# Split weight buffers assigned by a table, the next stage's first weights loaded and split during the last blocks, and GpSimd held until the norms are done

**Profile.** The page is one execution under the profiler, slowest core; times in us unless marked ns, Lnnn a source line. Parts: engine busy times, 40 slices in busy tenths (PEclk is TensorE's granted clock), DMA queues, the critical chain, the costliest instruction groups (busy, mean ns, idle before and its releaser), DMA issues.

```text
span 1897.2 us, 24286 instructions
## 1 busy us (share of the span) xinstructions
PE 1692.5 (89%) x9444; PEld 1071.0 (56%) x9444; DVE 878.2 (46%) x1175; ACT 441.0 (23%) x679; POOL 363.7 (19%) x119
## 2 busy tenths in 40 slices
PE   6989889999889999786899999999986989799776
PEld 2863579999589999664733444334332433344222
DVE  5767579988549988676321221221121212122012
ACT  3324544443334443454200000000000000000001
POOL 1632035553245553553000000000000000000000
PEclk8998989999999999898799999999998989899988
DMA  8623358886338877443599999999999999999994
GB/s 326 238 88 105 118 211 279 285 282 233 137 141 280 286 277 242 150 178 111 231 403 422 421 422 421 421 422 421 420 421 421 421 421 420 421 415 418 422 421 196
DMA packets 100607, 586.61 MB, mean 309 GB/s; under 512 B 12225, under 2 KB 13505, under 8 KB 45153
## 3 DMA queue, kind: packets, MB, share of 16 engines
q1 hardware_dynamic: 100512, 585.35, 79.1%
HBM read 584.26 MB, written 1.05 MB: 309 GB/s over the span
## 4 chain that ended last, share of the span: by engine, by line
PE 57%; DVE 19%; DMA 16%; issue 4%; SPq 3%; ACT 2%; DVEq 0%; ACTq 0%
PE psum L1032 21%; PE psum L1048 10%; DVE accl L1617 7%; DMA araw<-ada_dram 7%; DMA mraw<-dn_dram 4%; PE psum L611 3%; PE psum L1008 3%; PE psum L612 3%; PE psum L613 3%; SPq L398 2%; DMA mraw<-gu_dram 2%; PE psum L1061 2%; DVE accl L1616 2%; DMA mlast<-gu_dram 1%; DVE work L1672 1%
## 5 line engine op out<-in xcount | busy, mean ns | idle before, releaser
L1552 POOL TENSOR_TENSOR wl<-raw,wh 128x1024 fp32r<-128x1024 f32 (+1 forms) x100 | 353.9, 3549 | 510.5 <-ACT wh L1160 291.1
L1032 PE MATMUL psum<-mraw,xsat 128*64 128x512 f32 (+2 forms) x1648 | 413.6, 640 | 40.0 <-DMA mraw<-gu_dram 26.5
L1032 PEld LDWEIGHTS psum<-mraw,xsat 128*64 128x64 f32 (+2 forms) x1648 | 137.3, 143 | 271.5 <-issue 270.5
L1048 PE MATMUL psum<-mraw,xsat 128*64 128x512 f32 (+2 forms) x848 | 208.1, 636 | 12.7 <-DMA mraw<-dn_dram 9.9
L793 PE MATMUL psum<-ah,wh 128*128 128x256 f32 x704 | 203.8, 289 | 15.6 <-DVE al L1676 11.0
L794 PE MATMUL psum<-al,wh 128*128 128x256 f32 x704 | 201.9, 287 | 0.0
L795 PE MATMUL psum<-ah,wl 128*128 128x256 f32 x704 | 201.7, 287 | 0.0
L611 PE MATMUL psum<-ah,wh 128*128 128x256 f32 (+1 forms) x440 | 136.0, 309 | 32.6 <-DVE al L1676 9.5
L1032 PE MATMUL psum<-mlast,xsat 128*64 128x512 f32 (+2 forms) x400 | 146.3, 653 | 16.6 <-DMA mraw<-gu_dram 16.6
L793 PEld LDWEIGHTS psum<-ah,wh 128*128 128x128 f32 x704 | 137.5, 195 | 17.4 <-issue 11.5
L2190 DVE TENSOR_TENSOR oacc<-psum,oacc 128x512 f32<-128x512 f32 x60 | 38.7, 686 | 222.8 <-PE psum L1061 222.8
(11 more groups left out here) (354 smaller groups left out, 2548.0 us busy)
## 6 DMA issues: line engine op xcount, KB each, us to landing
mraw<-gu_dram SPq DMA_DIRECT2D x206, 1024.0 KB, 20.2
mraw<-dn_dram SPq DMA_DIRECT2D x106, 1024.0 KB, 25.5
araw<-ada_dram SPq DMA_DIRECT2D x128, 512.0 KB, 4.5
mlast<-gu_dram SPq DMA_DIRECT2D x50, 1024.0 KB, 21.4
raw<-ffa_dram SPq DMA_DIRECT2D x44, 1024.0 KB, 7.4
raw<-blk_dram SPq DMA_DIRECT2D x56, 512.0 KB, 3.4
raw<-ffb_dram SPq DMA_DIRECT2D x44, 512.0 KB, 5.6
mlast<-dn_dram SPq DMA_DIRECT2D x22, 1024.0 KB, 26.4
```

Source lines behind the costliest of these rows:

```text
L1032: last = mm(ps[4 + n][a * w:(a + 1) * w, :], xs[:, k * P + a * w:k * P + (a + 1) * w], slots[slot][:, i * 2 * D + n * 512:i * 2 * D + (n + ...
L1048: last = mm(ps[n][a * w:(a + 1) * w, :], at[:, k * P + a * w:k * P + (a + 1) * w], slots[slot][:, i * D + n * 512:i * D + (n + 1) * 512], ...
L1552: sub = lambda o, a, b: nc.gpsimd.tensor_tensor(o, a, b.bitcast(F32), ALU.subtract)
```

**Old kernel.**

- Time, median of 3: 1897.08 us
- Profiled execution, own time: 1898.97 us
- Its span: 1897.2 us
- Granted TensorE clock, mean: 0.941
- PE busy: 1692.5 us (89%)
- DVE, ACT, POOL busy: 878.2, 441.0, 363.7 us
- PE busy in the first feed-forward, 284 to 450 us: 159.17 of 166.00 us, 284 GB/s loaded
- One norm step on DVE (L1672), most of them: 0.40 us
- Loads, median us to landing: modulation chunk 4.5, part A 7.4, part B 5.6, block 3.4

**Computes.**

```python
# first block, layer 0: latent attention and a short convolution; layer 1: a 2D Fourier mixer
h = rmsnorm(x, norm1_g[i]) * (1 + sc1) + sh1          # sc1, sh1, g1, ...: c @ ada_w[i], 6 x 1024 columns
x = x + g1 * mixer(h)                                  # layer 0 ends in @ w_o, layer 1 in @ w_fourier
h = rmsnorm(x, norm2_g[i]) * (1 + sc2) + sh2
x = x + g2 * ((silu(h @ w1) * (h @ w3)) @ w2)          # hidden width 2816
# second block: h @ w_in, window attention beside a gated linear recurrence, merged @ w_out,
# a router over 32 experts (4 for each token), the experts, a last norm
```

**Patch.** Split buffers come from the table `SPLIT`, so that feed-forward part A of tiles 0 and 1 can be written to buffers 0 to 3 while the last blocks use 4 and 5; raw blocks get a second place (`RAW`) behind the feed-forward parts. The first parts of each feed-forward are loaded earlier, ahead of modulation chunks 28 to 47 in the first layer, and split between the last blocks. The first three blocks behind each feed-forward are split at its end. GpSimd waits for a norm to be done before it splits further blocks.

```diff
+SPLIT = [b % 6 for b in range(B_O)] + [0, 1, 4, 5, 2, 3, 4, 5] * 2 + [0, 1, 4, 5, 2, 3] * 2 + [0, 1] + [4, 3, 5, 2, 0, 1, 5, 2]
+SPLIT_BEFORE = [max([k + 1 for k in range(b) if SPLIT[k] == SPLIT[b]], default=0) for b in range(NB)]
+RAW = [(5120 if B_O + NRAW <= b < B_2 + NRAW else 0) + (b % NRAW) * D for b in range(NB)]
...
# SyncE
-            for b in range(B_O + NRAW, B_O + NSPLIT):
-                blk(b)
             ada(26)
             ada(27)
-            for b in range(B_O + NSPLIT, B_F):
+            sp.wait_ge(s_v, 4)
+            for b in range(B_O + NRAW, B_F):
                 blk(b)
-            for n in range(28, 48):
-                ada(n)
...
+            def ffn_first(l):
+                if l == 0:
+                    sp.wait_ge(s_lo, B_O + 2)
+                else:
+                    sp.wait_ge(s_flo, NF)
+                    sp.wait_ge(s_fblo, NF)
+                ffn_a(l, 0, ffna_d[l, 0])
+                ffn_b(l, 0, ffnb_d[l, 0])
+                if l == 0:
+                    sp.wait_ge(s_lo, B_O + NRAW)
+                ffn_a(l, 1, ffna_d[l, 1])
...
+            ffn_first(0)
+            for n in range(28, 48):
+                ada(n)
             ffn(0)
-            for b in range(B_F, B_2):
+            for b in range(B_F + NRAW, B_2 - 2):
+                blk(b)
+            ffn_first(1)
+            for b in range(B_2 - 2, B_2):
                 blk(b)
             ffn(1)
...
# ScalarE, and the same order on GpSimd
+            def last_blocks(l, end):
+                act.wait_ge(s_blk, end - 6)
+                ffn_hi(l, 0, 16)
+                block_hi(end - 2)
+                block_hi(end - 1)
+                act.wait_ge(s_blk, end - 2)
+                ffn_hi(l, 1, 16)
...
# ScalarE, end of ffn(l)
+                next_block = B_F if l == 0 else B_2
+                act.wait_ge(s_fgu, (l + 1) * NF - 1)
+                block_hi(next_block)
+                block_hi(next_block + 1)
+                act.wait_ge(s_fdn, (l + 1) * NF)
+                block_hi(next_block + 2)
...
# GpSimd
-            for b in range(B_F):
+            for b in range(B_F - 2):
                 block_lo(b)
+            last_blocks(0, B_F)
             ffn(0)
-            for b in range(B_F, B_2):
+            for b in range(B_F, B_F + NRAW):
                 block_lo(b)
+            pool.wait_ge(s_h, 3 * DJ)
+            for b in range(B_F + NRAW, B_2 - 2):
+                block_lo(b)
+            last_blocks(1, B_2)
             ffn(1)
+            for b in range(B_2, B_2 + NRAW):
+                block_lo(b)
...
-            for b in range(B_2, NB):
+            pool.wait_ge(s_hl, 4 * DJ)
+            for b in range(B_2 + NRAW, NB):
                 if B_OUT2 <= b < B_OUT2 + 4:
                     gelu_arg(b - B_OUT2)
+                if b == B_OUT2 + 4:
+                    pool.wait_ge(s_mnl, 8)
                 block_lo(b)
```

More of the change, by code:

```diff
@@ L46 @@
 NB = 56
-NRAW, NSPLIT = 3, 6
+NRAW = 3
+SPLIT = [b % 6 for b in range(B_O)] + [0, 1, 4, 5, 2, 3, 4, 5] * 2 + [0, 1, 4, 5, 2, 3] * 2 + [0, 1] + [4, 3, 5, 2, 0, 1, 5, 2]
+SPLIT_BEFORE = [max([k + 1 for k in range(b) if SPLIT[k] == SPLIT[b]], default=0) for b in range(NB)]
+RAW = [(5120 if B_O + NRAW <= b < B_2 + NRAW else 0) + (b % NRAW) * D for b in range(NB)]
 WIN = [(0, (0, 1, 2, 3)), (0, (4, 5, 6, 7)), (1, (0, 1)), (1, (2, 3)), (1, (4, 5)), (1, (6, 7))]
@@ L389, in blk @@
                     sp.wait_ge(s_lo, b - NRAW + 1)
-                sp.dma_start(raw[:, (b % NRAW) * D:(b % NRAW + 1) * D], blk_d[b]).then_inc(s_raw[b % NRAW], 16)
+                sp.dma_start(raw[:, RAW[b]:RAW[b] + D], blk_d[b]).then_inc(s_raw[b % NRAW], 16)
             def expert_load(i, number=None):
@@ L442, in ffn_b @@
                 sp.dma_start(raw[:, 2 * FA + slot * D:2 * FA + (slot + 1) * D], src).then_inc(s_fbraw[slot], 16)
-            def ffn(l):
[L445 to L450, removed]
+            def ffn_first(l):
[9 more added lines that the diff above has]
+                ffn_a(l, 1, ffna_d[l, 1])
+            def ffn(l):
+                sp.wait_ge(s_lo, B_F - 1 if l == 0 else B_2)
+                ffn_b(l, 1, ffnb_d[l, 1])
                 base_n = 48 + 48 * l
@@ L466, in ffn @@
                         ffn_b(l, u % 2, ffnb_d[l, bass.ds(f, 1), :, :].rearrange("a p n -> p (a n)"))
+                shared = B_F + 1 if l == 0 else B_2 + 2
+                for b in range(shared - 1, shared + 2) if l == 0 else range(B_2, B_2 + NRAW):
+                    if b != shared:
+                        blk(b)
                 for j in range(6):
                     ada(base_n + 40 + j)
+                sp.wait_ge(s_fblo, (l + 1) * NF)
+                blk(shared)
                 if l == 0:
@@ L472, in ffn @@
                     sp.dma_start(tabs[:, :, :, :], tab_d).then_inc(s_par, 16)
[L473 to L477, removed]
                 for j in range(6, 8):
                     ada(base_n + 40 + j)
+            ffn_first(0)
+            for n in range(28, 48):
+                ada(n)
             ffn(0)
-            for b in range(B_F, B_2):
+            for b in range(B_F + NRAW, B_2 - 2):
+                blk(b)
+            ffn_first(1)
+            for b in range(B_2 - 2, B_2):
                 blk(b)
             ffn(1)
+            sp.wait_ge(s_flo, 2 * NF)
             for b in range(B_2 + NRAW, B_V2):
@@ L508, in _ @@
                 expert_load(i)
-            sp.wait_ge(s_blk, NB - 3)
+            sp.wait_ge(s_blk, NB - 6)
             for i in range(n0, n1):
@@ L604, in block_product @@
                 wait(pe, s_ev, b - 1)
-                w0 = (b % NSPLIT) * D
+                w0 = SPLIT[b] * D
                 for j in range(DJ):
@@ L875, in _ @@
                 for j in range(DJ):
-                    w = slice((B_V2 % NSPLIT) * D + j * P, (B_V2 % NSPLIT) * D + (j + 1) * P)
+                    w = slice(SPLIT[B_V2] * D + j * P, SPLIT[B_V2] * D + (j + 1) * P)
                     tok = slice(t * P, (t + 1) * P)
@@ L1158, in block_hi @@
                 act.wait_ge(s_raw[b % NRAW], 16 * (b // NRAW + 1))
-                wait(act, s_blk, b - NSPLIT + 1)
-                A(wh[:, (b % NSPLIT) * D:(b % NSPLIT + 1) * D], raw[:, (b % NRAW) * D:(b % NRAW + 1) * D], ACT.Copy
-                  ).then_inc(s_hi, 1)
+                wait(act, s_blk, SPLIT_BEFORE[b])
+                A(wh[:, SPLIT[b] * D:(SPLIT[b] + 1) * D], raw[:, RAW[b]:RAW[b] + D], ACT.Copy).then_inc(s_hi, 1)
             def load_table(function):
@@ L1171, in norm_squares @@
                     A(work[:, j, 0:T], x[:, j, :], ACT.Square).then_inc(s_sq, 1)
-                    if n == 3 and j == 5:
-                        ffn_hi(1, 0, 16)
             def loop_row(l):
@@ L1267, in _ @@
                 v_copy(t)
-            for b in range(B_O + NRAW, B_O + NSPLIT):
+            for b in range(B_O + NRAW, B_F - 2):
                 block_hi(b)
@@ L1300, in _, with ffn_hi @@
             A(ah3[:, 3, 0:T], ps[1][:, 0:T], ACT.Copy).then_inc(s_ao, 1)
-            for b in range(B_O + NSPLIT, B_F):
-                block_hi(b)
+            def ffn_hi(l, slot, loaded):
+                act.wait_ge(s_fraw[slot], 32 + loaded + l * NF * 8)
+                w = slice(slot * FA, (slot + 1) * FA)
+                A(wh[:, w], raw[:, w], ACT.Copy).then_inc(s_fhi, 1)
+            def last_blocks(l, end):
[6 more added lines that the diff above has]
+            last_blocks(0, B_F)
             def x_by_blocks(b):
@@ L1308, in x_by_ffn @@
                 return lambda j: act.wait_ge(s_x, DJ * k + j + 1)
[L1310 to L1313, removed]
             def ffn(l):
@@ L1347, in _ @@
             act.wait_ge(s_blk, B_F)
-            ffn_hi(0, 0, 16)
             h_hi(1, 3)
-            ffn_hi(0, 1, 16)
             ffn(0)
@@ L1357, in _ @@
             act.wait_ge(s_fdn, 1 + NF)
-            for b in range(B_F, B_F + NRAW):
+            for b in range(B_F + NRAW, B_2 - 2):
                 block_hi(b)
@@ L1373, in _ @@
             h_hi(3, 9)
-            ffn_hi(1, 1, 16)
             ffn(1)
@@ L1381, in _ @@
             act.wait_ge(s_fdn, 1 + 2 * NF)
-            block_hi(B_2)
             norm_root(4)
-            for b in range(B_2 + 1, B_2 + NRAW):
-                block_hi(b)
             h_hi(4, 12)
-            for b in range(B_2 + NRAW, B_2 + NSPLIT):
+            for b in range(B_2 + NRAW, B_2 + 6):
                 block_hi(b)
@@ L1391, in _ @@
             A(lam[:, 1, :], lam[:, 0, :], ACT.Exp, scale=-1.0).then_inc(s_lru, 1)
-            for b in range(B_2 + NSPLIT, B_XG):
+            for b in range(B_2 + 6, B_XG):
                 block_hi(b)
@@ L1556, in block_lo, with ffn_lo, last_blocks @@
                 pool.wait_ge(s_hi, b + 1)
-                s = slice((b % NSPLIT) * D, (b % NSPLIT + 1) * D)
-                sub(wl[:, s], raw[:, (b % NRAW) * D:(b % NRAW + 1) * D], wh[:, s]).then_inc(s_lo, 1)
-            def ffn(l):
[L1561 to L1567, removed]
```

(25 more changed lines are left out.)

**Effect.** The kernel now needs 0.74% more time.

The changed kernel takes 1913.19 us (median), against 1897.83 us for the kernel before in the same series; the ratio is 1.0074 (95% interval 1.0057 to 1.0091). The profiled execution took 1913.19 us, its span 1911.4 us, 14.2 us more than the span before. One of the 13 executions of the changed kernel took 2584.96 us at a granted clock of 0.606, and the ratio leaves it out.

The account below looks back on a forecast made before the run. The prediction took the chain of dense stages to bound the kernel, with the seams between stages deciding. Gains of 23 us less 6 and 3 left 14 us: 1883 us, range 1869 to 1895 us.

Parts of the forecast that it names:

- the price of the moved splits: Output projections and last residual adds: the moved splits delay VectorE there, an estimated 2 us at each of three seams.
- 23 us of gains: Seams between dense stages: 4.3 + 6 + 4.2 + 4 + 4.4 us saved, all on the chain.
- 9 us of prices: 6 us for VectorE delayed by splits at three seams, 3 us for softmax steps delayed by the load queue.
- That VectorE loses time to GpSimd's splits in the norms: At the seams VectorE stands still while GpSimd splits weights; ahead of the first feed-forward 4.3 us are lost.
- Norm 2: Norm after the first feed-forward: it meets three block splits, and its steps from 488.37 on lose about 6 us.
- Norm 4 and the scan: Norm after the second feed-forward loses 4.2 us; gated scan before the output projection, two splits moved, about 4 us.
- The gain in the steps of norm 1: Norm ahead of the first feed-forward: three steps take 5.55 us beside a 4.49 us split, 4.3 us lost.
- TensorE's 2.2 us wait for the second weight tile, twice: Each feed-forward: the second weight tile, split only after the norm, makes TensorE wait; 4.4 us counted as gain.
- The 2.5 MB of first weights ahead of the chunks: Load queue during attention: about 7 us of loads ahead of modulation chunks, some 3 us of which delay the softmax steps.
- That the expert stage passes on what it is given: Expert stage streams weights only after the router, so it should start earlier by what is saved.
- The way named to the other side: Attention held back 9 us, residual adds stalled 4.5 us at three seams, expert stage absorbing part of the gain: 1900 us.

**Why the prediction was wrong.**

The forecast was 1883 us, a gain of 14; the kernel took 1913.19, 0.74% longer than before. In what follows norms 1 and 3 stand ahead of the two feed-forwards, norms 2 and 4 behind them, and the merged norm ahead of the second block's output projection; stages are timed between the reciprocals that open these norms. Each feed-forward weight tile is loaded as a part A and a part B.

The main cause of the outcome is ScalarE's program order at the end of both feed-forwards. The change lets it copy the first three weight blocks of the next stage there, ahead of the norm's squares. One of them is loaded behind six chunks of the modulation matrix, each of which waits for VectorE; ScalarE stood 9.2 and 8.5 us for it (blocks 27 and 36). For block 36 the profile names no releaser, but its load was issued at 776.97 and its copy started at 781.95, as 485.45 and 490.14 for block 27, and the one other thing that ScalarE's program waits for there, the last down product, was done by about 775.4 us. From the last modulation sum of the loop to the norm the stretch grew from 22.60 to 30.68 and from 23.55 to 31.41 us, 15.9 us in all. With the late copies, and GpSimd's splits of the same blocks, moved behind the norm, the copies of the blocks that follow moved behind those that the Fourier product waits for, and everything else of the change left in, the ratio to the kernel before fell from 1.0074 to 0.9983, 17 us, which is more than the whole loss; the two stretches, then 22.60 and 22.65 us, gave 16.8 us of it. The Trainium skill says in "Perfetto Trace Analysis" (section "Tensor Engine Instruction (MATMUL, LD_WEIGHTS)") that ScalarE, VectorE and GpSimd work strictly first in, first out; the trace agrees, with the squares at 493.57 us although VectorE had been writing their input since 484.91.

The step that failed is the price of the moved splits. It read: they delay VectorE's residual adds, an estimated 2 us at each of three seams, 6 us. That looked only at VectorE and GpSimd. Each split has a copy of ScalarE ahead of it and a load ahead of that, and the sum had no term for either; the queue's order in the change's own code, a block behind six chunks and a wait on the last part B, showed it. At the two seams behind the feed-forwards the price was 8.1 and 7.9 us and not 2. VectorE's adds, the one thing that the prediction had priced, started just 0.9 us later there, counted from the last sum of the loop (15.80 us in place of 14.89 at both seams); the other 7.2 and 7.0 us lie between the adds and the reciprocal, where VectorE stood idle for ScalarE.

The rest of the sum missed as well. It set 23 us of gains against 9 us of prices. In the traces the gains came to 13 us (1.4 and -0.3 in the two feed-forward loops, 4.7 and 7.2 behind them) and the prices to 27 (7.1 in attention, 3.9 in the output projection behind it, 8.1 and 7.9 at the ends of the feed-forwards). The other steps, in their order:

- That VectorE loses time to GpSimd's splits in the norms was right. Three norm steps fell from 5.55 to 1.28 us at norm 1 and from 5.39 to 1.28 at norm 4. The Trainium skill says in "SBUF — State Buffer" (section "Who interferes with whom") that a VectorE instruction with two SBUF inputs contends with a GpSimd instruction that reads SBUF. The trace agrees: the split of a part B by VectorE, two SBUF inputs, took 5.63 us at 290.64 and at 583.87, each time a quarter of a microsecond behind the start of a GpSimd split of 4.8 us, and 1.21 to 1.23 us the other 42 times.
- Norm 2 was put at 6 us of gain. The stage from norm 2 to norm 3 got 4.7 us shorter. Norm 4 and the scan were put at 8.2 us; the stage from norm 4 to the merged norm got 7.2 us shorter in this trace, but with all six traces of kernels that have the change the gain on the one trace before lies anywhere from 3.2 to 8.9 us.
- The gain in the steps of norm 1 was 4.3 us, and little of it was kept, as the point on the second weight tile shows. Besides, the stage ahead, from attention's last product to norm 1, got 3.9 us longer. Four splits of GpSimd, 17.81 us without a break from 247.06 us on, now lie in the output projection. They hold up not the residual adds but the chunk sums that stand between them in VectorE's order. The timeline of VectorE in the changed kernel, 236 to 270 us:

```profile
248.65 5.09 DVE L1648 SCALAR_TENSOR_TENSOR acc<-araw,csil,acc 128x1024 f32<-128x1024 f32 x1
253.66 0.47 DVE L1761 SCALAR_TENSOR_TENSOR x<-psum,mod,x 128x256 f32<-128x256 f32 x1
254.05 3.00 DVE L1648 SCALAR_TENSOR_TENSOR acc<-araw,csil,acc 128x1024 f32<-128x1024 f32 x1
...
260.93 5.02 DVE L1648 SCALAR_TENSOR_TENSOR acc<-araw,csil,acc 128x1024 f32<-128x1024 f32 x1
```

  Chunk sums of 1.28 us take 3.00 to 5.09, the residual adds between them 0.47. No run undid this part alone; it is read from the trace.
- TensorE's 2.2 us wait for the second weight tile, twice, did go away, but brought next to nothing: from norm 1's reciprocal to the last sum of the loop it is 200.21 us before and 198.85 changed, although the norm alone is 4.3 us shorter, and 197.15 and 197.41 us in the second feed-forward. The wait came back in another place: through the first feed-forward TensorE waited 16.5 us before (259 to 460 us; 2.2 of them for the split weights, 6.8 for the norm and 7.5 for the second part of the gated product, `ml` of VectorE) and 16.9 us changed (270 to 470 us; 3.1 for the norm, 13.8 for `ml`). What sets the pace there looks like the loads: part A of the fifth tile is issued 27.8 us behind the norm's reciprocal before (287.04 - 259.29) and 26.7 us changed (296.96 - 270.26), because in the changed kernel it stands behind the load of a part B whose buffer is freed by just that VectorE split of 5.63 us. This too is read from the trace and wasn't tried.
- The 2.5 MB of first weights ahead of the chunks were rightly seen to delay attention, and put at 3 us; attention ended 7.1 us later. The timeline of VectorE in the changed kernel, 176 to 198 us, has the wait:

```profile
183.62 0.15 DVE L1900 RECIPROCAL srow<-srow 128x1 f32<-128x1 f32 x1
189.17 1.29 DVE L1648 SCALAR_TENSOR_TENSOR acc<-araw,csil,acc 128x1024 f32<-128x1024 f32 x1 [5.39 <-DMA araw<-ada_dram]
```

  One chunk took 9.33 us to land and VectorE stood 5.39 us for it with the softmax steps behind it. With the loads put behind chunk 39 alone the ratio was 1.0043, 6 us less than changed, and attention ended 4.9 us earlier. The three traces with the loads ahead all have this wait: the third softmax reciprocal comes 6.9 to 7.6 us behind the second. In the kernel before and in the three traces with the loads behind chunk 39 it comes 2.56 us behind. That is 5.0 of the 7.1 us; the cause of the other 2 is not shown.
- That the expert stage passes on what it is given was right: from the merged norm to the end it is 1017.68 us before and 1017.92 changed. The loss ahead of it arrived in full.
- The way named to the other side had the held-up attention in it and stalls of the residual adds at three seams; 1900 us was its time, which its own numbers do not add up to (23 us less 9 and three times 4.5 leaves the kernel where it was). The held-up attention was there; the size came from ScalarE, which it did not name.

With the ScalarE order and the loads both mended the kernel took 1886.99 us, ratio 0.9923. Two waits, at the ends of the feed-forwards and in attention, had turned a gain into a loss. That this is near the forecast time is in part luck and does not bear out the forecast's sum: of the 8.7 us put on norm 1's steps and the second weight tile its two feed-forward loops kept 2.1 (197.50 us against 200.21 before, and 197.80 against 197.15).

**What to carry to other kernels.**

When work moves to an earlier place in an engine's program, ask of each moved instruction not only whether the engine is idle there but when its input lands, and what stands behind it in program order. Here a load was as late as the slowest thing ahead of it in its queue, and that was another engine's pace (485.45 us, behind six chunks that VectorE summed). A mended wait can come up again one stage on, as it did here, so look for the new releaser in the trace before judging the idea by the total.

**What was not expected of the hardware.**

VectorE instructions with one PSUM and one SBUF input went through while GpSimd split: in the kernel before, products of the gate at 278.60 and 279.04 us took 0.41 and 0.42 us, as elsewhere, while two splits ran from 273.02 to 283.12 us, and the next instruction, the first step of a chunk sum with its input in SBUF, took 4.30 us in place of 0.75. So here it depended on where the operands lay whether a residual add or a sum was held up; the changed kernel shows the same, with residual adds of 0.47 us between chunk sums of 3.00 to 5.09 us.

Executions of one kernel differ by 10 to 18 us, and part of that may lie in the second block's mixer, though only one execution of each kernel was profiled: with ScalarE's late copies and the first loads both moved, the profiled execution was the slowest of its four (1893.94 us) and took 104.5 us from norm 4 to the merged norm, where the kernel with the copies alone moved took 99.7. The stretches behind the feed-forwards, by contrast, took 22.59 or 22.60 us and 22.65 or 22.66 us in all four kernels that had the late copies moved.
